# One-hot blocks of 128 places for the compaction of chosen tokens, with the slot's half carried in the value columns

## The diff under test

The block of a tile is 128 columns wide: VectorE compares the slot, less 128 where it is 128 or more, with 0 to 127. A flag (slot at least 128) multiplies the five values into a second set of columns, and the first set is the values less the second. One product a tile then sums both halves in 10 columns. An unchosen token's slot is still far outside of the block.

```diff
--- before.py
+++ after.py
@@ -2599,11 +2599,12 @@
         yt = k.sb("yt", [P, KD, ROWS])
         yo = g.yo
         hot_room = k.sb("onehot", [P, 2, D])
-        onehot = hot_room.bitcast(BF16).rearrange("p a (t c) -> p (a t) c", c=CAP_L)
+        onehot = hot_room.bitcast(BF16).rearrange("p a (t c) -> p (a t) c", c=P)[:, 0:NT - 1, :]
         owner, mask_c = k.sb("owner", [P, P // CAP_C]), k.sb("mask_c", [P, 2, NE])
         got_c, share_c = g.got_c, k.sb("share_c", [P, 2, NE])
         gate_c, token_c = k.sb("gate_c", [P, 2]), k.sb("token_c", [P, 2, P])
-        pos_e, val_e = k.sb("pos_e", [P, NT - 1]), k.sb("val_e", [P, NT - 1, NV], BF16)
+        pos_e, second_e = k.sb("pos_e", [P, NT - 1]), k.sb("second_e", [P, NT - 1])
+        val_e = k.sb("val_e", [P, NT - 1, 2, NV], BF16)
         got = k.sb("got", [P, 2, 8])
         idx = [k.sb(f"idx{n}", [P, 2], U32) for n in range(3)]
         gate = [k.sb(f"gate{n}", [P, 2]) for n in range(3)]
@@ -2800,10 +2801,8 @@
                 pe.wait_ge(hot_done, e + 1)
                 if not first_tiles(e, 1):
                     pe.wait_ge(idx_done, e)
-                for half in range(2):
-                    for t in range(NT - 1):
-                        mm = pe.matmul(ps_i[:, half, 0:NV], onehot[:, t, P * half:P * half + P], val_e[:, t, :],
-                                       start=(t == 0), stop=(t == NT - 2))
+                for t in range(NT - 1):
+                    mm = pe.matmul(ps_i[:, :, 0:NV], onehot[:, t, :], val_e[:, t, :, :], start=(t == 0), stop=(t == NT - 2))
                 mm.then_inc(comp_done, 1)
 
             def bank_free(turn):
@@ -3140,10 +3139,14 @@
                 hots.start(e)
                 if not first_tiles(e, 1):
                     dve.wait_ge(comp_done, e)
-                dve.tensor_copy(val_e[:, :, :], g.vals[:, 1:NT, bass.ds(e, 1), :].rearrange("p t o v -> p t (o v)"))
-                hots.link(dve.tensor_copy(pos_e[:, :], g.pos[:, 1:NT, bass.ds(e, 1)].rearrange("p t o -> p (t o)")))
+                pos = g.pos[:, 1:NT, bass.ds(e, 1)].rearrange("p t o -> p (t o)")
+                val = g.vals[:, 1:NT, bass.ds(e, 1), :].rearrange("p t o v -> p t (o v)")
+                hots.link(dve.tensor_scalar(second_e[:, :], pos, float(P), None, ALU.is_ge))
+                dve.tensor_tensor(val_e[:, :, 1, :], val, second_e[:, :].unsqueeze(2).broadcast_to([P, NT - 1, NV]), ALU.mult)
+                hots.link(dve.scalar_tensor_tensor(pos_e[:, :], second_e[:, :], -float(P), pos, ALU.mult, ALU.add))
+                dve.tensor_tensor(val_e[:, :, 0, :], val, val_e[:, :, 1, :], ALU.subtract)
                 for t in range(NT - 1):
-                    ins = dve.tensor_scalar(onehot[:, t, :], g.slots[:, :], pos_e[:, t:t + 1], None, ALU.is_equal)
+                    ins = dve.tensor_scalar(onehot[:, t, :], g.slots[:, 0:P], pos_e[:, t:t + 1], None, ALU.is_equal)
                 ins.then_inc(hot_done, 1)
                 hots.end(e)
```

## What the kernel has to compute

```python
def expert_choice_ffn(h, w_router, w_gate, w_up, w_down):
    b, L, D = h.shape                                  # latent: L = 2048, D = 1024
    cap = CAPACITY_FACTOR * L // N_EXPERTS             # 256 latent tokens an expert, 16 context tokens
    affinity = jax.nn.softmax(jnp.einsum('bld,de->ble', h, w_router).astype(jnp.float32), axis=-1)
    gate, idx = lax.top_k(jnp.swapaxes(affinity, 1, 2), cap)
    xe = jax.vmap(lambda hb, ib: hb[ib])(h, idx)
    hid = jax.nn.silu(jnp.einsum('becd,edf->becf', xe, w_gate)) * jnp.einsum('becd,edf->becf', xe, w_up)
    ye = jnp.einsum('becf,efd->becd', hid, w_down) * gate[..., None].astype(h.dtype)
    return jax.vmap(lambda ib, yb: jnp.zeros((L, D), yb.dtype).at[ib.reshape(-1)].add(yb.reshape(-1, D)))(idx, ye)
```

## Baseline

| | |
|---|---|
| time, median of 3 runs | 2226.5 us (2223.79 to 2228.15) |
| the profiled execution's span | 2219.3 us |
| TensorE busy | 2141.9 us (97%), weight loads 1996.0 us (90%) |
| VectorE busy | 1367.9 us (62%) |
| ScalarE busy | 1003.6 us (45%) |
| GpSimd busy | 258.8 us (12%) |
| compaction products (line 2805) | 512, together 15.37 us of modelled busy time |

### Its profile

The page is one execution under the profiler, slowest core; times in us unless marked ns, Lnnn a source line. Parts: engine busy times, 40 slices in busy tenths (PEclk is TensorE's granted clock), DMA queues, the critical chain, the costliest instruction groups (busy, mean ns, idle before and its releaser), DMA issues.

```text
span 2219.3 us, 39700 instructions
## 1 busy us (share of the span) xinstructions
PE 2141.9 (97%) x15666; PEld 1996.0 (90%) x15666; DVE 1367.9 (62%) x2050; ACT 1003.6 (45%) x1760; POOL 258.8 (12%) x366
## 2 busy tenths in 40 slices
PE   6999999998999999799999999999999999999996
PEld 4878888896888888699999999999999999999995
DVE  3758445336888887865655665665556466555565
ACT  4743222125565554444444454454444444444653
POOL 1200000013222221200000000000000000000113
PEclk9999999999999999899999999999999999999998
DMA  9633444366344442356656566565656656566795
GB/s 296 238 109 119 137 146 145 103 213 229 115 135 134 151 157 100 114 173 199 205 165 202 195 178 191 189 215 157 205 190 188 189 184 212 166 193 197 261 304 186
DMA packets 320973, 398.69 MB, mean 180 GB/s; under 512 B 11726, under 2 KB 273758, under 8 KB 319070
## 3 DMA queue, kind: packets, MB, share of 16 engines
q1 hardware_dynamic: 293230, 299.27, 41.7%
q0 software_dynamic: 22624, 88.62, 13.3%
q10 hardware_dynamic: 5024, 9.50, 1.2%
HBM read 320.74 MB, written 77.14 MB: 179 GB/s over the span
## 4 chain that ended last, share of the span: by engine, by line
PE 51%; DMA 3%; DVE 2%; ACT 1%; issue 1%; POOL 0%; ACTq 0%; POOLq 0%; DVEq 0%
PE experts_ps_r L2892 48%; PE experts_ps_x L2870 1%; PE experts_ps_o L2880 1%; DMA out_y_sample<-experts_xg 1%; DMA out_y_sample<-experts_onehot 1%; DMA out_y_sample<-experts_xf 1%; PE experts_ps_i L2805 1%; ACT experts_whi L2973 0%; ACT experts_junk L3007 0%; DMA x<-kept_yo,experts_idx 0%; DVE experts_wlo L3135 0%; DVE experts_onehot L3146 0%; DMA experts_xg<-x,experts_idx 0%; POOL kept_raw L2771 0%; DVE kept_raw L3241 0%
## 5 line engine op out<-in xcount | busy, mean ns | idle before, releaser
L3135 DVE TENSOR_TENSOR experts_wlo<-kept_raw,experts_whi 128x2048 fp32r<-128x2048 f32 x192 | 439.8, 2291 | 388.7 <-ACT experts_whi L2973 388.6
L2892 PE MATMUL experts_ps_r<-experts_xhi,experts_whi 128*128 128x272 f32 x2048 | 603.0, 294 | 4.2 <-DVE experts_wlo L3135 3.0
L2892 PE MATMUL experts_ps_r<-experts_xhi,experts_wlo 128*128 128x272 f32 x2048 | 594.2, 290 | 0.0
L2892 PE MATMUL experts_ps_r<-experts_xlo,experts_whi 128*128 128x272 f32 x2048 | 590.1, 288 | 0.0
L2892 PEld LDWEIGHTS experts_ps_r<-experts_xhi,experts_whi 128*128 128x128 f32 x2048 | 386.5, 189 | 5.2 <-issue 3.0
L2892 PEld LDWEIGHTS experts_ps_r<-experts_xlo,experts_whi 128*128 128x128 f32 x2048 | 387.4, 189 | 0.0
L2892 PEld LDWEIGHTS experts_ps_r<-experts_xhi,experts_wlo 128*128 128x128 f32 x2048 | 386.0, 188 | 0.0
L2973 ACT ACTIVATE experts_whi<-kept_raw 128x2048 fp32r<-128x2048 f32 x192 | 366.1, 1908 | 0.0
L2892 PE MATMUL experts_ps_r<-experts_hhi,experts_whi 128*128 128x272 f32 x1024 | 301.3, 294 | 2.0 <-DVE experts_hlo L3308 1.9
L2892 PE MATMUL experts_ps_r<-experts_hhi,experts_wlo 128*128 128x272 f32 x1024 | 296.5, 290 | 0.0
L2892 PE MATMUL experts_ps_r<-experts_hlo,experts_whi 128*128 128x272 f32 x1024 | 294.9, 288 | 0.0
(11 more groups left out here) (547 smaller groups left out, 3199.5 us busy)
## 6 DMA issues: line engine op xcount, KB each, us to landing
kept_raw<-in_w_gate SPq DMA_DIRECT2D x64, 1024.0 KB, 5.3
kept_raw<-in_w_up SPq DMA_DIRECT2D x64, 1024.0 KB, 5.4
kept_raw<-in_w_down SPq DMA_DIRECT2D x64, 1024.0 KB, 5.3
shared_whalf<-in_w_ada SPq DMA_DIRECT2D x16, 1024.0 KB, 5.1
ssd_mz<-mixed SPq DMA_DIRECT2D x17, 768.0 KB, 8.9
mixed<-front_acc POOLq DMA_DIRECT2D x12, 1024.0 KB, 4.4
ssd_xs<-resid SPq DMA_DIRECT2D x17, 512.0 KB, 4.1
early_wa<-in_w_ada ACTq DMA_DIRECT2D x4, 2048.0 KB, 20.9
```

Of the source, the lines that this page charges most:

```text
L2892: mm = pe.matmul(dst, w[:, c % RING, kk, cols], r[:, kk, :], start=(kk == 0 and q == 0), stop=(kk == KD - 1 and q == 2))
L3135: dve.tensor_tensor(wlo[:, c % RING, :, :], raw[:, c % RAW, :, :], whi[:, c % RING, :, :].bitcast(F32), ALU.subtract).then_inc(wlo_done, 1)
```

## A guess before measuring

The prediction took TensorE to bound the expert loop. It summed 5.7 us (loop bursts), 0.8 us (two bursts before the loop) and 0.6 us (VectorE's preparation) to 7.1 us off 2226.5: 2219.4 us, range 2216.3 to 2222.4.

## Measured

Change in run time: +1.0%.

The changed kernel took 2249.29 us (median of 4 runs, 2245.23 to 2251.85) against 2225.14 us (4 runs, 2222.79 to 2228.15) for the kernel before: a ratio of 1.0105, 95% interval 1.0091 to 1.0119. It is 24 us slower, where a gain of 7 us was forecast. The profiled spans differ by the same amount: 2243.5 against 2219.3 us.

The account below looks back on a forecast made before the run.

Parts of the forecast that it names:

- What TensorE issues in the loop is paid in full: Expert loop: TensorE, busy 1073.95 of 1074.00 us, pays for every product; halving a 0.82 us burst saves 0.41 us.
- The 14 halved bursts of the loop: Bursts of compaction products inside the expert loop: 0.41 us saved in each, 5.7 us in all, on the path setting the end.
- VectorE has room to spare: Expert loop, 956 to 2030 us: VectorE is busy only 628.06 us, so its shorter preparation is hidden there.
- VectorE's preparation of the one-hot blocks: Comparisons save 1.1 us, small operations add 0.4: net 0.7 us an expert, exposed twice before the loop, counted as 0.6 us.
- The 0.8 us forecast for the two bursts ahead of the loop: Before the loop, where TensorE waits for VectorE's one-hot blocks: two more halved bursts were to give 0.8 us.
- The strongest way to a slower kernel: Nothing saved on TensorE, added VectorE operations delay the start by about 1 us: 2227.5 us; chance of slower 0.03.
- the two terms forecast for the start: Before the loop: 0.8 us from two halved TensorE bursts and 0.6 us from VectorE's shorter preparation.

## Afterwards

### Why the prediction was wrong, and by what

The prediction took 7.1 us off, for 16 products fewer an expert on TensorE, the engine that bounds the loop over the experts. The change made the kernel 24 us slower.

**The main cause.** The shorter burst of compaction products on TensorE moved VectorE's split of the next weights (`wlo`, which reads two tiles and takes 2.29 us) from 0.33 us behind the start of the second of GpSimd's two gathers of token rows to 0.13 us ahead of it. GpSimd's instruction for that gather then took 3.0 us in place of 0.97 us, the rows landed after TensorE needed them, and TensorE waited for them 12 times up to 2060 us, 20.4 us in all, where it had waited for none. In three of 13 turns the granted clock of TensorE fell behind such a wait as well, at about 1.5 us each. With the products issued twice, so that only the burst's length was restored, the kernel took 2223.3 us against 2223.7 us before. With the short burst kept and the split pushed behind the gather's start by a sum over one tile, it took 2216.6 us. With an addition of two tiles in place of that sum, equally long and at the same place, it took 2251.6 us. The same addition put into the kernel before made that one 2245.2 us.

The Trainium skill, SBUF — State Buffer, section "SBUF: two separate sides", says that VectorE and GpSimd share one pair of ports, and that a VectorE instruction with two SBUF inputs blocks a GpSimd instruction that reads SBUF until it has finished. The traces agree for the gathers, which read their indices from SBUF: they were held beside two-tile instructions of 2.3 us (2.56 to 3.02 us, where they began 0.09 to 0.6 us inside) and not beside the one-tile sum (1.00 us). The page also has it that whichever starts first keeps the pair for its whole length. Here `wlo` took 2.29 us when it began 0.3 us inside a running gather, and 2.29 us otherwise, so that half is not borne out by this case, as far as the profile's rough spans of GpSimd can tell.

**Step by step.**

- *What TensorE issues in the loop is paid in full, so half of each burst of 0.82 us is saved.* The size was right. The burst fell to 0.42 us, and where the gathers were left in peace the period of the loop went from 77.31 to 76.90 us. Ten columns cost no more than five.
- *The 14 halved bursts of the loop give 5.7 us, all on the path that sets the end.* This step failed. It held that nothing else was close behind TensorE's path, because TensorE was busy throughout. A path without waits can still have others that are nearly as long: the gathered rows landed 1.3 to 1.9 us before TensorE took them up, 1.6 us on the average, and the prediction read this nowhere. The held gather took 2.0 us of it, the longer way to landing 0.9 us and the shorter burst 0.4 us, which left TensorE 1.8 us of waiting a turn.
- *VectorE has room to spare*, read from its busy time of 628 of 1074 us. True of its time, and beside the point: it was the instant at which one instruction of VectorE began that mattered. The prediction never asked what else would start earlier once TensorE was done earlier.
- *VectorE's preparation of the one-hot blocks is 0.7 us shorter an expert, which gives 0.6 us before the loop.* It was mis-sized. A comparison of 128 columns took 0.163 us and not 0.13, the four small operations cost 0.50 us more and not 0.4, and the whole went from 3.47 to 3.44 us. The 0.8 us forecast for the two bursts ahead of the loop was not isolated by any run. With the burst's length restored, the kernel was at the time of before (ratio 0.9997, interval 0.9987 to 1.0007).
- *The strongest way to a slower kernel: an added chain on VectorE delays the start, or products of ten columns take over twice as long, 2227.5 us.* Neither occurred (a product took 26 ns as before), and the price was 1 us where 24 us were lost. It was looked for in the instructions that the change touches, and the loss lay in two that it doesn't.

The forecast of 7.1 us is what the change gives once the gathers are free: the kernel with the one-tile sum is 7.1 us faster than before (interval 4.4 to 9.1 us), of which 14 x 0.41 = 5.7 us is the loop's. That the remaining 1.4 us equals the two terms forecast for the start may be luck: in the profiled executions the loop's first burst came at 1020.52 us with the sum against 1020.77 us before.

**What stays open.** The addition differs from the sum in two ways: it reads two tiles, and it writes 2048 elements where the sum writes two. The experiments show that such an instruction holds a gather, and do not tell the second input from the writing. One place behind the loop speaks for the second input: a VectorE instruction that reads one tile in SBUF and one in PSUM, and writes 512 elements to SBUF, did not hold a gather that began 0.21 us inside it. It is shorter than the addition, and no run varies the two apart. Why the rows of a held gather took 0.5 to 0.9 us longer from the instruction's end to landing is open as well. Of the 7.4 us that the waits leave over in the profiled execution, the three falls of the clock account for about 4.5 us; this rests on the comparison of two turns with equal waits, and no run isolates it. The 0.2 us left in each turn is not explained.

### What to carry to other kernels

Before shortening work on the engine that bounds a loop, list what is released by its end on the other engines, and what those instructions run beside: half a microsecond of shift can put a two-tile VectorE instruction in front of an indirect DMA that GpSimd issues. Read the slack of every transfer that the bounding engine consumes, from landing to use, since the absence of waits doesn't give it (here 1.6 us, against a hold of 2.0 us). When a kernel loses more than the changed part ever cost, compare the length of unchanged instructions first: here GpSimd's busy time, 24 us up for the same 52 instructions, named the place at once. (It is 12 gathers times 2.04 us; that the kernel lost 24 us as well is chance.)

### What the runs showed of the hardware

- A gather's instruction on GpSimd, 0.93 to 1.0 us, was held when it began inside a VectorE instruction with two tiles in SBUF as inputs. It took 3.0 us when it began 0.09 to 0.13 us inside one of 2.29 us, 2.56 us at 0.6 us inside, and about 1.9 us at 1.25 us inside. In all six kernels, every gather that began 0.09 to 1.28 us inside such an instruction ended 0.81 to 0.92 us after it. Beside a sum over one tile it took 1.00 us.
- The order at the start counts. In the kernel before, a gather that began 0.03 us after such an instruction was not held:

```profile
949.57 1.29 DVE L3192 TENSOR_TENSOR experts_xlo<-experts_xf,experts_xhi 128x1024 fp32r<-128x1024 f32 x1
949.60 0.94 POOL L2710 DMA_INDIRECT experts_xg<-normed,experts_idx  x1 [9.61 <-PE experts_ps_r L2821]
```

  In the kernel after, the same pair stood 0.26 us apart, and the gather was held:

```profile
948.27 1.21 DVE L3195 TENSOR_TENSOR experts_xlo<-experts_xf,experts_xhi 128x1024 fp32r<-128x1024 f32 x1
948.53 1.77 POOL L2711 DMA_INDIRECT experts_xg<-normed,experts_idx  x1 [10.00 <-PE experts_ps_r L2820]
```

  In the first pair it was VectorE's instruction that took longer, 1.29 us in place of 1.21 to 1.23 us for all the others of its shape. It is a single case.
- A VectorE instruction with one tile in PSUM and one in SBUF, which writes to SBUF, did not hold a gather (kernel after, behind the loop). The gather ended 0.42 us after it, and 0.47 and 0.58 us after it at this place in the two kernels with the two-tile addition:

```profile
2213.18 0.75 DVE L3269 SCALAR_TENSOR_TENSOR kept_raw<-experts_ps_r,experts_gate,kept_gm_rows 128x512 f32<-128x512 f32 x1 [1.99 <-PE experts_ps_r L2861]
2213.39 0.96 POOL L2779 DMA_INDIRECT experts_xg<-x,experts_idx  x1 [0.30 <-issue]
```

- Idle times of TensorE of 2.2 us were followed by a lower granted clock in some turns (0.76 and 0.83 in windows of 7 us about it) and by none in others. In the loops of the three kernels with held gathers the clock fell six times, each time behind a wait of 2.1 to 2.9 us, and never behind one of 1.8 us or less; four waits of 2.1 to 2.5 us had no fall behind them. With waits alike, 2.24 and 2.23 us, the turn with the fall took 1.5 us longer.
- Halving the columns of a bf16 comparison on VectorE, from 256 to 128, took it only from 0.197 to 0.163 us each.
